# Hybrid decoder layer on 8 cores: own and halo rounds of q, ga, gA and the up pairs 1 to 4 in another order

**Profiler page.** The page is one execution under the profiler, slowest core; times in us unless marked ns, Lnnn a source line. Parts: engine busy times, 40 slices in busy tenths (PEclk is TensorE's granted clock), DMA queues, the critical chain, the costliest instruction groups (busy, mean ns, idle before and its releaser), DMA issues.

```text
span 364.9 us, 6160 instructions; the slowest of 8 cores (363.7 to 364.9 us)
## 1 busy us (share of the span) xinstructions
PE 354.9 (97%) x2491; PEld 213.0 (58%) x2491; DVE 177.9 (49%) x372; ACT 148.7 (41%) x256; POOL 43.3 (12%) x79
## 2 busy tenths in 40 slices
PE   7799999999999999999999999999999999999994
PEld 4588557467685787886486767753343544345431
DVE  2854725306859466047437486654431254235701
ACT  3563611037474661275265563745011431223211
POOL 1001004006041130005013050300000000000000
PEclk9999999999999999999999999999999999999998
DMA  7999899393453714062792709899999999999961
GB/s 207 323 305 296 309 295 327 108 317 110 151 196 115 232 52 181 0 155 101 244 322 67 251 31 291 286 294 330 285 341 340 348 360 333 338 341 322 348 221 29
DMA packets 14053, 86.67 MB, mean 238 GB/s; under 512 B 1719, under 2 KB 2759, under 8 KB 4040
## 3 DMA queue, kind: packets, MB, share of 16 engines
q1 hardware_dynamic: 13474, 86.00, 71.6%
q10 hardware_dynamic: 550, 0.27, 0.3%
HBM read 85.73 MB, written 0.26 MB: 236 GB/s over the span
## 4 chain that ended last, share of the span: by engine, by line
PE 95%; DMA 2%; DVE 1%; ACT 0%; SPq 0%; issue 0%
PE bank L1262 26%; PE bank L1272 13%; PE bank L1340 9%; PE bank L1344 8%; PE bank L1341 8%; PE bank L1598 5%; PE bank L1247 4%; PE bank L1252 4%; PE bank L1248 4%; DMA w_raw<-weights_dram 2%; PE bank L1413 2%; PE bank L1390 1%; PE bank L1352 1%; PE bank L1392 1%; PE bank L1391 1%; PE bank L1580 1%
## 5 line engine op out<-in xcount | busy, mean ns | idle before, releaser
L1340 PE MATMUL bank<-h_hi,w_hi 128*128 128x512 f32 x128 | 52.1, 407 | 0.0
L1341 PE MATMUL bank<-h_lo,w_hi 128*128 128x512 f32 x128 | 50.4, 394 | 0.0
L1262 PE MATMUL bank<-w_raw,g_f 128*64 128x512 f32 x160 | 36.5, 598 | 0.0
L1262 PE MATMUL bank<-w_raw,h_own 128*64 128x512 f32 x160 | 36.5, 598 | 0.0
L877 DVE TENSOR_TENSOR w_lo<-w_raw,w_hi 128x2048 fp32r<-128x2048 f32 x12 | 27.3, 2285 | 13.1 <-ACT w_hi L595 13.1
L1344 PE MATMUL bank<-h_hi,w_lo 128*128 128x512 f32 x128 | 32.4, 395 | 0.0
L981 DVE TENSOR_SCALAR f_t<-k_t,hc 128x512 f32<-128x512 f32 x8 | 3.9, 486 | 51.5 <-ACT k_t L745 51.5
L1247 PE MATMUL bank<-w_hi,h_hi 128*128 128x512 f32 x64 | 26.8, 419 | 2.1 <-DVE h_lo L937 2.1
L1340 PEld LDWEIGHTS bank<-h_hi,w_hi 128*128 128x128 f32 x128 | 24.1, 188 | 8.1 <-issue 2.9
L1344 PEld LDWEIGHTS bank<-h_hi,w_lo 128*128 128x128 f32 x128 | 24.1, 188 | 5.7
L568 POOL TENSOR_TENSOR k_t<-k_t,f_t 128x445 f32<-128x445 f32 x8 | 8.1, 1008 | 162.0 <-DVE f_t L986 162.0
(11 more groups left out here) (222 smaller groups left out, 532.0 us busy)
## 6 DMA issues: line engine op xcount, KB each, us to landing
w_raw<-weights_dram SPq DMA_DIRECT2D x77, 1024.0 KB, 13.5
x_in<-x_dram SPq DMA_DIRECT2D x4, 512.0 KB, 11.5
lru_w<-lru_w_dram SPq DMA_DIRECT2D x1, 1024.0 KB, 20.9
v_own<-v_tm ACTq DMA_DIRECT2D x2, 132.0 KB
valid<-there_dram SPq DMA_DIRECT2D x1, 256.0 KB, 23.3
x_own<-x_dram SPq DMA_DIRECT2D x2, 128.0 KB, 13.8
g_post<-gains_dram SPq DMA_DIRECT2D x2, 128.0 KB, 11.2
g_pref<-gains_dram SPq DMA_DIRECT2D x2, 128.0 KB, 9.6
```

What stands on the lines that cost most here:

```text
L1262: ins = MM(acc[OWN * c:OWN * c + OWN, :], x[:, k0 + k, HALO:M], w_raw[RAW_SLOT[tiles[c]]][:, HALF * k:HALF * k + HALF], start=first and k ...
L1340: MM(psum, part_of(w_hi, k), h_hi[:, k, :], start=k == 0, stop=False)
L1341: MM(psum, part_of(w_hi, k), h_lo[:, k, :], start=False, stop=False)
```

**Starting point.**

| | before |
|---|---|
| time, median of 3 | 366.88 us |
| the profiled execution: its own time | 366.7 us |
| its span on the slowest core (8 cores: 363.7 to 364.9) | 364.9 us |
| TensorE busy | 354.9 us (97%), 2491 matmuls |
| VectorE, ScalarE, GpSimd busy | 177.9, 148.7, 43.3 us |
| weights and inputs moved | 86.67 MB, mean 238 GB/s |
| TensorE's idle time by releaser | 2.3 us constants, 2.1 us first `h_lo`, 0.8 us last square |
| mean granted clock of the 8 cores | 0.995 to 0.999 |

**Computes.**

```python
h = rmsnorm(x, norm_pre_mix)                    # (512, 1024), float32
xa, ga, q, fz, vi, og, gate_a, gate_b = split(h @ w_in, 8)   # each (512, 1024)
ya = rg_lru(causal_dwconv(xa), ...) * gelu(ga)
ob = hgrn2(q, fz, vi, lb) ; yb = norm(ob) * silu(og)
mix = sigmoid(gate_a) * (ya @ w_branch_a) + sigmoid(gate_b) * (yb @ w_branch_b)
x = x + rmsnorm(mix @ w_out)
up = causal_dwconv(rmsnorm(x) @ w_up, 3 taps)   # (512, 5632)
x = x + rmsnorm((gelu(up_gate) * up_value) @ w_down)
```

**Patch.** For q (before the loop), for the products of the two slots that hold both halves (ga behind head 0, gA behind head 4) and for the up pairs 1 to 4, the order on TensorE becomes own a, own b, halo a, halo b. `attend` and `up_turn` stand between own a and own b. The other products (og, gB, v, z, out, up pair 0) keep their order.

```diff
--- before.py
+++ after.py
@@ -1294,6 +1294,20 @@
                     pe.wait_ge(own_read, READ[prior[1]])
                 halo_rounds(tiles, h_own, k0, bank[B_HALO][:, halo_acc], h == "a", h == "b").then_inc(tile_done, 2)
 
+            def own_whole(w, prior, between=None):
+
+                a, b = tiles_of(w, "a"), tiles_of(w, "b")
+                landed(a)
+                pe.wait_ge(own_read, READ[prior[0]])
+                own_rounds(a, h_own, 0, bank[B_OWN], True, False)
+                if between:
+                    between()
+                landed(b)
+                own_rounds(b, h_own, KT, bank[B_OWN], False, True)
+                pe.wait_ge(own_read, READ[prior[1]])
+                halo_rounds(a, h_own, 0, bank[B_HALO][:, halo_acc], True, False).then_inc(tile_done, 2)
+                halo_rounds(b, h_own, KT, bank[B_HALO][:, halo_acc], False, True).then_inc(tile_done, 2)
+
             def v_product(g, prior, after=None):
 
                 tiles = [TILE[f"v{g}a"], TILE[f"v{g}b"]]
@@ -1430,8 +1444,7 @@
 
             v_product(0, None)
             pe.wait_ge(h_own_ready, 2)
-            own_product("q", "a", ("v0.2", "v0.3"))
-            own_product("q", "b", None)
+            own_whole("q", ("v0.2", "v0.3"))
             PRIOR = {"ga": ("qT0", "qT1"), "og": ("gaT0", "gaT1"), "gA": ("v1.2", "v1.3"), "gB": ("gA", "gA~")}
             for j in range(HEADS):
                 if j:
@@ -1447,6 +1460,10 @@
                 keys_turned(j)
                 if j:
                     summed(j - 1)
+                if len(SLOTS[j]) == 2:
+                    w = SLOTS[j][0][:-1]
+                    own_whole(w, PRIOR[w], between=lambda: attend(j))
+                    continue
                 for i, f in enumerate(SLOTS[j]):
                     if f == "v1":
                         v_product(1, ("ogT0", "ogT1"), after=lambda: attend(j))
@@ -1560,13 +1577,14 @@
                 own_acc, halo_acc_p = bank[(4, 0)[p % 2]], bank[(5, 1)[p % 2]][:, halo_acc]
                 if p >= 2:
                     pe.wait_ge(up_read, 2 * p - 2)
-                for h in "ab":
-                    tiles = [TILE[m] for m in up_pair(p, h)]
+                halves = [[TILE[m] for m in up_pair(p, h)] for h in "ab"]
+                for i, tiles in enumerate(halves):
                     landed(tiles)
-                    own_rounds(tiles, g_f, KT * (h == "b"), own_acc, h == "a", h == "b")
-                    halo_rounds(tiles, g_f, KT * (h == "b"), halo_acc_p, h == "a", h == "b").then_inc(tile_done, 2)
-                    if h == "a":
+                    own_rounds(tiles, g_f, KT * i, own_acc, i == 0, i == 1)
+                    if i == 0:
                         up_turn(p - 1)
+                for i, tiles in enumerate(halves):
+                    halo_rounds(tiles, g_f, KT * i, halo_acc_p, i == 0, i == 1).then_inc(tile_done, 2)
 
             p = PAIRS
             pe.wait_ge(up_read, 2 * p - 2)
```

**Predicted.** The prediction took TensorE to bound the kernel wherever the change acts; 0.78 us for up pairs, ga and gA plus 0.28 for q gave 1.06 us, so 366.88 - 1.06 = 365.8 us, range 365.2 to 366.9.

**Outcome.** New time over old: 0.9963, so close to no change.

The changed kernel takes 365.39 us, median of 6 runs (364.83 to 366.10), against 366.88 us before (6 runs, 366.29 to 367.39). The ratio is 0.9963 with a 95% interval of 0.9948 to 0.9979: faster by 0.8 to 1.9 us.

A forecast was written before the change was run, and what follows sets the result against it.

The forecast's parts named there:

- TensorE bounds the kernel where the change acts: Up pairs: TensorE busy 44.00 of 44.00 us at clock 1.00, so only what shortens its own stream can count.
- A change of form costs about 0.13 us: Halo blocks: 64 matmuls in one piece take 3.59 us instead of 3.72; joining two own blocks saves 0.1 to 0.16.
- The sum, 0.78 us for the up pairs, ga and gA and 0.28 us for q: Up pairs 1 to 4, ga, gA: 6 x 0.13 us; q: 0.13 + 0.15; together 1.06 us, all on the path.
- The first turn, 1.86 us earlier, should just not wait: First `up_turn`: starts at about 291.4 us, its halo read by ScalarE at 291.08; other turns have over 2 us slack.
- The rival, tiles of half a released 4 us later: Transfers: later releases leave queues short, a down tile arrives late, 368 us; given little, slower by over 0.2% 0.08.

**Why the prediction was right, and what it left out.**

Forecast were 365.8 us in a range of 365.2 to 366.9, with a chance of 0.57 for faster by over 0.2%; measured were 365.39 us against 366.88, faster by 0.8 to 1.9 us. (A product such as q, ga or gA, or an up pair, has own rounds, for the core's own tokens, and halo rounds, in two halves a and b. The turns are small transposes between blocks. A block is a run of matmuls of one form, that is, rows by columns of the array: 128*64 for own rounds, 128*32 for halo rounds, 64*128 for turns.)

The main cause of the outcome: the change saves eight beginnings of a block (one in each of four up pairs, one in ga, one in gA, two in q), at 0.14 to 0.15 us each, on an engine that is busy for 97% of the span. From q's first own matmul to the end of the down product, the last large product, the kernel takes 317.96 us instead of 319.12, 1.16 us less.

- **TensorE bounds the kernel where the change acts.** Right. It was busy for 44.00 of 44.00 us in the up pairs before and after, at full clock, so all that its stream lost came off the time.
- **A change of form costs about 0.13 us.** Right in mechanism, a little small in size. Halo rounds of both halves take 3.59 us together and 1.86 each alone; own rounds 7.02 and 3.58. With own and halo rounds alternating at every contraction block (92 blocks more) the undisturbed cores needed 13.6 us more, 0.148 us a block, whether the block has 4 matmuls or 64. Sending half of the halo rounds to another accumulator bank changed nothing (317.96 us again), and moving the turn behind the own rounds, which joins these too, took another 0.15 us off each up pair. (The kernel with the other bank leaves half b out of the halo's result; its matmuls are the same.) So what is paid for is the beginning of a run of one form behind another form; the bank, the number of moving columns and the raise of a semaphore between the halves cost nothing that shows. The Trainium skill, TensorEngine Tiling (Array Packing), section Key Properties, says that "Changing tiling mode (not just tile) drains the TensorE". By that rule going from 64-wide to 32-wide matmuls should cost and going from half a to half b should not; the traces agree, with 0.14 to 0.15 us and nothing. The trace shows one more mark of such a beginning: inside a block the next weights are loaded while a matmul runs, at the change of form the first load starts only with the first matmul (rows in the last section). That the 0.14 us are a drain, and not only this load that no longer runs ahead, is not shown by any run here.
- **The sum, 0.78 us for the up pairs, ga and gA and 0.28 us for q.** On the slowest core the stretches measured 0.55 us for the four up pairs, 0.13 for ga, 0.15 for gA and 0.29 for q, 1.12 in all, against 1.06; the 0.04 us that are left of 1.16 lie within the scatter of 0.07. For joined own rounds 0.15 us stood in the sum, and 2 x 3.58 - 7.02 = 0.14 were measured. With the up pairs alone changed the distance was 318.55 us, so q, ga and gA hold 0.59.
- **The first turn, 1.86 us earlier, should just not wait, and the others have over 2 us of slack.** Right for the turns that moved: ScalarE's read ended at 291.11 us and the first turn began at 291.4; behind pair 1 the read ended at 300.24 and the turn began at 302.7. Of the two turns that did not move, the one of pair 4 had 1.5 us (334.10 to 335.58) and the last 0.4 (342.02 to 342.43). None waited.
- **The rival, tiles of half a released 4 us later, so that a down tile lands late.** It did not happen. The DMA engines stayed at a share of 1.00 in the up pairs (332 GB/s), the waits of TensorE listed on the 8 cores name no weight tile, and with the up pairs alone changed the gain there was what the blocks give, 0.57 us.
- **What the prediction did not see.** In the old order q's first halo rounds begin 3.58 us behind the start of its own rounds and need the read of v's last bank by ScalarE, which can be late when a weight tile lands late: 0.2 us of waiting on one core of the kernel before, 0.4 us and under 0.2 us on two cores of the kernel with only the up pairs changed. The joined order asks for it 3.44 us later and no core waited, though on one core the read ended 0.7 us after the halo rounds of the old order would have begun. Where the slowest core is one of these, the change is worth some tenths more. The step that was left out is thus the wait that q's halo rounds sometimes ended on; the prediction looked at the waits of one core only.

The medians differ by 1.49 us, 0.33 more than the 1.16 of the traces. The interval (0.8 to 1.9) holds both. How much of the 0.33 is that wait and how much is chance in the start of the program, which moves q's beginning between 38.6 and 40.6 us, stays open. So the mechanism is what was forecast, and that the median fell by 0.4 us more than forecast is in part not explained.

**What to carry to other kernels.**

When TensorE is busy without a break, count the blocks of matmuls of equal form in its stream, not only the matmuls: in this kernel each beginning of an own or halo block was 0.14 to 0.15 us, and reordering work into fewer blocks took it off with no matmul removed. Ask of each interleaving whether it hides a wait that is really there; where the chain shows none, it only pays for the changes. Small products of another form put between two blocks (here a transpose) part them as well, but moving one later can turn into a wait for data read later in its turn: with the turns behind the own rounds of both halves 0.14 us of the 0.6 came back that way.

**What the runs showed of the hardware.**

- Between blocks of the same 32-wide form, changing the accumulator bank and going from 256 to 128 moving columns cost nothing that can be seen (0.43 and 0.22 us in turn, with no extra).
- The first product of `attend`, a small one of form 128*64, took 1.02 us behind own rounds, which have that form, and 1.17 us behind a block of form 128*128, 0.15 us more. Behind halo rounds the first matmul of form 128*128 held the chain for 0.43 us and the next for 0.23, so that beginning is about 0.2 us; this is read from the rows of the kernel before, slowest core, and no run tests it:

```profile
50.82 0.43 PE bank L1340
51.26 0.23 PE bank L1341
```

- Between own and halo rounds no weights are loaded ahead. Timeline of the kernel before, from own to halo rounds of an up pair: the last own matmuls start at 296.76 us, and the first halo load only at 297.28, with the first halo matmul, 0.81 us after the load before it had ended. It is so in all 15 places of that core where halo rounds follow own rounds; where the line changes but not the form (L1580 to L1584 and back, own rounds to `attend`), the load runs ahead.

```profile
296.76 0.60 PE L1262 MATMUL bank<-w_raw,g_f 128*64 128x512 f32 x2
297.28 0.37 PEld L1272 LDWEIGHTS bank<-w_raw,g_f 128*32 128x32 f32 x12 [0.81 <-issue]
297.28 0.64 PE L1272 MATMUL bank<-w_raw,g_f 128*32 128x256 f32 x8
```

  In the middle of q's joined own rounds (kernel after) the loads for the next matmuls start while earlier matmuls run, 0.28 us after the loads before them:

```profile
43.11 1.46 PE L1262 MATMUL bank<-w_raw,h_own 128*64 128x512 f32 x6
43.54 0.14 PEld L1262 LDWEIGHTS bank<-w_raw,h_own 128*64 128x64 f32 x2 [0.28 <-issue]
```

- In the kernel with alternating rounds TensorE waited ahead of q on all 8 cores. Behind waits of 4.4, 3.0 and 2.1 us three cores went to windows of 2 us at a granted clock of 0.50 to 0.68, near the lower of its two levels (1.2 of 2.4 GHz), and needed 1.6 us more; behind waits of 3.3, 2.9, 1.8, 1.7 and 1.6 us the clock of the other five stayed at 1.00. So the length of the wait alone does not say whether the clock falls. Core 2 (2.1 us of waiting), then core 5 (3.3 us):

```profile
42.00:44.00 2.00, 2.00 (x12) 0.30 (x4) 0.43 (x1) 1.83 (x1) 0.00 (x0) 0.50 0.74 157
...
42.00:44.00 2.00, 1.78 (x14) 0.58 (x16) 1.92 (x1) 0.54 (x2) 0.00 (x0) 1.00 0.92 375
```

- The stretch from q to the end of the down product, which holds most of the 2491 matmuls, repeats within 0.07 us over the cores of an execution, so a difference of 0.15 us can be read from it where the whole time scatters by over 1 us.
